# Attention, merge and expert entry handed to the engines in another order: a two-block layer on one core

### What is the reference?

```python
# Attention, merge and expert entry handed to the engines in another order: a two-block layer on one core
y_a = rwkv_out(...)                  # two-way scan over ctx and x, per-head group norm, gate
y_b = na_mixer(...)                  # 8 heads: q, k = rms_norm(.)*gain; window keys + all 256 ctx keys
x = x + m2 * ((sigmoid(g_a)*(y_a @ proj_a) + sigmoid(g_b)*(y_b @ proj_b)) @ w_out)
t = modulate(rms_norm(x), m3, m4)
scores = sigmoid(t @ router_w)       # 16 experts: best group of 4, then its top 2
x = x + m5 * sum_e gate[:, e] * ((silu(t @ w1[e]) * (t @ w3[e])) @ w2[e])
# Attention, merge and expert entry handed to the engines in another order: a two-block layer on one core
```

### What does the change do?

Attention: the gain is kept as a column (64 channels on partitions) and applied by ACT as it copies the transposed q and k out; the gain row's product on DVE goes, q is kept in one buffer and each head's logits contract over its own 64 partitions, so the zeros go too; logits use four banks and run three heads ahead; POOL masks the bias tile by tile, one before and one after its other preparations; four small gain DMAs move to the head of POOL's queue.

Mixer and merge: the attention side of the merge comes first. Panel NP0 is now proj_b; DVE makes its high part too, ahead of round 2. The transposes of yb, their copies and remainders stand between rounds 2 and 3. PE multiplies proj_b during the group norm, with the transposes of the mixer's tiles inside and behind it. proj_a is split behind that. Gates are loaded as soon as their place is free (after round 2 and after round 3), x and the modulation rows once the gates have landed.

Route and expert entry: the norm runs per tile as x1 comes in; the router's logits are made with the router's weights as stationary operand, 24 products of 256 columns, and its sigmoid is transposed back after w1 of expert 0; the split of n_w3(0) stands ahead of the router's choice on ACT and DVE; the constants of the second block are made inside experts 1, 2, 3 and 5.

```diff
     def att_pool(pool):
+        for i, g in enumerate((a["na_q_g"], a["na_k_g"])):
+            for half in range(2):
+                pool.dma_start(qg[64 * half:64 * half + 64, i:i + 1], g[0].unsqueeze(1)).then_inc(s_qg, 16)
...
         bias_rows(pool, 1)
+        bias_masks(pool, 1)
         rwkv_const_pool(pool)
+        bias_masks(pool, 0)
...
+    SB = (0, 1, 6, 7)
     def att_vector(dve):
...
             dve.tensor_tensor(zt, zt, bc(qk_rs[:, H * c:H * c + H], HD), ALU.mult)
-            dve.drain()
-            g = qg[:, 0 if c < NT else 1, :].unsqueeze(1).to_broadcast([P, H, HD])
-            dve.tensor_tensor(zt, zt, g, ALU.mult).then_inc(s_qn, 1)
...
     def att_scalar(act):
+            act.activation(dst, src, ACT.Copy, scale=g).then_inc(s_qTe, 1)
...
     def att_tensor(pe):
+        for n in range(NT * H + 4):
+            i = n
             if i < NT * H:
+                if i >= 4:
+                    pe.wait_ge(s_ex, i - 3)
+                hs = slice(64 * (h % 2), 64 * (h % 2) + 64)
+                pe.matmul(psum[:, SB[i % 4], :], qT[hs, h // 2, P * t:P * (t + 1)], kT[hs, h // 2, :],
                           start=True, stop=True).then_inc(s_S, 1)
+            i = n - 2
...
     def rwkv_vector(dve):
+        dve.wait_ge(s_raw[NP0 % NSLOT], 16 * (NP0 // NSLOT + 1))
+        dve.tensor_copy(WH[NP0 % NSLOT][:, :], RAW[NP0 % NSLOT][:, :]).then_inc(s_wh, 1)
         split_low(dve, NP0)
         chain_vector(dve, 2)
+        y_vector(dve, 0)
+        y_vector(dve, 1)
         chain_vector(dve, 3)
...
     def rwkv_scalar(act):
-        split_high(act, NP0)
         chain_scalar(act, 2)
+        y_scalar(act, 0)
+        y_scalar(act, 1)
         chain_scalar(act, 3)
...
+        split_high(act, NP0 + 1)
...
     def rwkv_tensor(pe):
         chain_tensor(pe, 2)
+        y_tensor(pe, 2)
+        y_tensor(pe, 3)
         chain_tensor(pe, 3)
...
     def merge_pool(pool):
+        for side in (1, 0):
+            pool.wait_ge(R["y"], 4 - 2 * side)
+            pool.dma_start(gt[side][:, :, :], gates_d[KT * side:KT * (side + 1)].rearrange("c p t -> p c t")
+                           ).then_inc(M["gt_in"], 16)
+        pool.wait_ge(M["gt_in"], 32)
         pool.dma_start(xres[:, :, :], a["x"][0].rearrange("(t p) d -> p t d", p=P)).then_inc(M["x_in"], 16)
...
+    def y_tensor(pe, j):
+        if j >= 2:
+            pe.wait_ge(R["mp"], 6)
+        else:
+            pe.wait_ge(R["done"], 2 - j)
...
     def merge_vector(dve):
+        low_part(dve, NP0 + 1, 0, 4)
+        low_part(dve, NP0 + 1, 1, 4)
+        y_vector(dve, 2)
+        low_part(dve, NP0 + 1, 2, 4)
+        y_vector(dve, 3)
+        low_part(dve, NP0 + 1, 3, 4)
...
     def merge_tensor(pe):
+        for side in (1, 0):
+            wh, wl = use_panel(pe, NP0 + 1 - side, 4)
+            pe.wait_ge(M["yL"], 4 - 2 * side)
             for c in range(KT):
...
+                if side == 1 and c == 5:
+                    pe.wait_ge(R["yE"], 4)
+                    y_tensor(pe, 1)
             pe.drain().then_inc(s_wdone, 1)
+            if side == 1:
+                y_tensor(pe, 0)
...
     def route_vector(dve):
+        x1_vector(dve, 1, 0)
+        norm2_vector(dve, 0, 1)
+        x1_vector(dve, 1, 1)
+        norm2_vector(dve, 0, 2)
+        norm2_vector(dve, 1, 1)
+        norm2_vector(dve, 1, 2)
         for j in range(4):
+            h2low_vector(dve, j)
+        split_low(dve, n_w3(0))
+        dve.wait_ge(M["scoT"], 1)
...
     def route_tensor(pe):
+        for k in range(KT):
+            i = three_pass(pe, psum[0:E, 4, 0:T], rwH[:, k, :], rwL[:, k, :], act2H[:, k, :], act2L[:, k, :],
+                           k == 0, k == KT - 1)
...
     def moe_vector(dve):
-        split_low(dve, n_w3(0))
...
             dve.drain().then_inc(M["acc"], 1)
+            if e in CONST2:
+                CONST2[e](dve)
...
+    CONST2 = {1: counts_vector, 2: masks_vector, 3: angles_vector, 5: cosines_vector}
...
     def moe_tensor(pe):
         moe_w1(pe, 0)
+        pe.wait_ge(M["sig"], 1)
+        for t in range(NT):
+            i = pe.transpose(psum[:, 6, E * t:E * (t + 1)], scoT[:, P * t:P * (t + 1)], ident[0:E, 0:E])
```

More of the change, by code:

```diff
@@ L496, in two_block_kernel @@
     attw = Region(act_off, 32 * KB)
-    qT = [attw.take(f"qT{i}", [P, H // 2, T]) for i in range(2)]
+    qT = attw.take("qT", [P, H // 2, T])
     kT = attw.take("kT", [P, H // 2, 2 * T])
@@ L567, in att_pool, with bias_masks @@
         bias_rows(pool, 1)
+        bias_masks(pool, 1)
         rwkv_const_pool(pool)
[L569 to L584, removed]
+        bias_masks(pool, 0)
+    def bias_masks(pool, t):
+        pool.wait_ge(s_bias[t], 16 * 2 * H)
+        for half in range(2):
+            b = bias[64 * half:64 * half + 64, t, :, :].rearrange("p h (a k) -> p (h a) k", a=4)
+            pool.affine_select(out=b[:, :, 0:48], in_=b[:, :, 0:48], compare_op=ALU.is_ge, fill=NEG,
+                               base=8 - 63, pattern=[[0, 32], [1, 48]], channel_multiplier=1)
+            pool.drain()
+            pool.affine_select(out=b[:, :, 16:64], in_=b[:, :, 16:64], compare_op=ALU.is_ge, fill=NEG,
+                               base=63 + 7 - 16, pattern=[[0, 32], [-1, 48]], channel_multiplier=-1)
+            pool.drain().then_inc(s_mask, 1)
     def heads(ap):
@@ L654, in att_scalar @@
             src = psum[:, b, :].rearrange("p (c n) -> p c n", c=4)
[L655 to L661, removed]
+            dst = qT[:, :, P * b:P * b + P] if b < NT else kT[:, :, P * (b - NT):P * (b - NT) + P]
+            g = qg[:, 0:1] if b < NT else qg[:, 1:2]
+            act.activation(dst, src, ACT.Copy, scale=g).then_inc(s_qTe, 1)
         for i in range(NT * H):
@@ L1555, in rwkv_sync @@
         sp.wait_ge(R["mp"], 4)
-        load_panel(sp, NP0, a["proj_a"][0].rearrange("(k p) n -> p k n", p=P))
+        load_panel(sp, NP0, a["proj_b"][0].rearrange("(k p) n -> p k n", p=P))
     act2H = Region(act_off, 8 * KB).take("act2_high", [P, KT, T], F32R)
@@ L1568, in two_block_kernel @@
     me2 = Region(after_front, 36 * KB)
-    yTH = me2.take("yT_high", [P, 2, H // 2, T], F32R)
-    yTL = me2.take("yT_low", [P, 2, H // 2, T], F32R)
-    gt = me2.take("gates", [P, 2, KT, T])
+    yTH, yTL, gt = [None, None], [None, None], [None, None]
+    for side in (1, 0):
+        yTH[side] = me2.take(f"yT_high{side}", [P, H // 2, T], F32R)
+        yTL[side] = me2.take(f"yT_low{side}", [P, H // 2, T], F32R)
+    for side in range(2):
+        gt[side] = me2.take(f"gates{side}", [P, KT, T])
     sc2 = me2.take("sc2", [P, D])
@@ L1601, in two_block_kernel @@
     gate = rtr.take("gate", [P, NT, E])
+    scoT = rtr.take("scoT", [E, T])
     n2st = stat[:, 64:80]
@@ L1699, in merge_tensor @@
-    def merge_tensor(pe):
-        for j in YJ:
-            if j < 2:
-                pe.wait_ge(R["done"], 2 - j)
-            src = yacc[:, j, :] if j < 2 else yb[:, j - 2, :]
-            for c in range(4):
-                i = pe.matmul(psum[:, j, P * c:P * (c + 1)], src[:, P * c:P * (c + 1)],
-                              (ident if j < 2 else flip)[:, :], start=True, stop=True)
-            i.then_inc(M["yT"], 1)
-        for side in range(2):
-            wh, wl = use_panel(pe, NP0 + side, 4)
-            if side == 0:
-                pe.wait_ge(M["yL"], 4)
+        x1_vector(dve, 0, 0)
@@ L2069, in moe_tensor @@
         moe_w1(pe, 0)
+        pe.wait_ge(M["sig"], 1)
+        for t in range(NT):
+            i = pe.transpose(psum[:, 6, E * t:E * (t + 1)], scoT[:, P * t:P * (t + 1)], ident[0:E, 0:E])
+        i.then_inc(M["scoT"], 1)
         for e in range(E):
@@ L2998, in _ @@
         route_scalar(act)
-        const2_scalar(act)
         moe_scalar(act)
```

198 lines of the change are left out of this document (98 added, 100 removed).

### What did one profiled run look like?

The page is one execution under the profiler, slowest core; times in us unless marked ns, Lnnn a source line. Parts: engine busy times, 40 slices in busy tenths (PEclk is TensorE's granted clock), DMA queues, the critical chain, the costliest instruction groups (busy, mean ns, idle before and its releaser), DMA issues.

```text
span 1975.5 us, 26699 instructions
## 1 busy us (share of the span) xinstructions
PE 1772.8 (90%) x11413; PEld 1527.0 (77%) x11413; DVE 1086.0 (55%) x1262; ACT 762.1 (39%) x838; POOL 184.7 (9%) x233
## 2 busy tenths in 40 slices
PE   6599988778567876999999999989999999999998
PEld 2378866556457776999999999977899987789996
DVE  5737636456543665555555555565555465664455
ACT  1223414443142313343343334356344455653434
POOL 0003341331230105000000000000000000000000
PEclk8699988796677878999999999999899999999999
DMA  8448530000331623455545545544345553335451
GB/s 288 167 175 283 182 59 1 6 20 4 78 85 43 247 86 126 173 177 201 177 172 193 190 171 187 197 158 147 111 154 192 178 196 138 128 134 197 172 204 73
DMA packets 150174, 289.72 MB, mean 147 GB/s; under 512 B 32334, under 2 KB 35485, under 8 KB 150056
## 3 DMA queue, kind: packets, MB, share of 16 engines
q1 hardware_dynamic: 135224, 270.47, 39.2%
q0 software_dynamic: 4896, 14.00, 2.3%
q10 hardware_dynamic: 9936, 3.54, 0.7%
HBM read 281.63 MB, written 6.37 MB: 146 GB/s over the span
## 4 chain that ended last, share of the span: by engine, by line
PE 78%; DVE 10%; ACT 4%; DVEq 3%; issue 2%; DMA 2%; ACTq 1%; POOLq 0%; POOL 0%; SPq 0%
PE psum L201 22%; PE psum L203 21%; PE psum L202 21%; DVE blk L1073 1%; PE psum L1363 1%; PE psum L1335 1%; PE psum L272 1%; PE psum L271 1%; DVE w_low L171 1%; PE psum L266 1%; PE psum L2776 1%; DMA gates<-gates_d 1%; PE psum L2800 1%; ACT w_high L166 1%; DVE outer L1070 1%
## 5 line engine op out<-in xcount | busy, mean ns | idle before, releaser
L171 DVE TENSOR_TENSOR w_low<-raw,w_high 128x4096 fp32r<-128x4096 f32 x106 | 468.5, 4420 | 329.4 <-ACT w_high L166 327.3
L166 ACT ACTIVATE w_high<-raw 128x4096 fp32r<-128x4096 f32 x108 | 390.3, 3615 | 274.0 <-DMA raw<-in_moe_w_dram 148.2
L201 PE MATMUL psum<-act_high,w_high 128*128 128x256 f32 (+1 forms) x1176 | 337.6, 287 | 16.2 <-DVE w_low L171 16.2
L202 PE MATMUL psum<-act_low,w_high 128*128 128x256 f32 (+1 forms) x1176 | 336.8, 286 | 0.0
L203 PE MATMUL psum<-act_high,w_low 128*128 128x256 f32 (+1 forms) x1176 | 336.6, 286 | 0.0
L201 PEld LDWEIGHTS psum<-act_high,w_high 128*128 128x128 f32 x1176 | 228.1, 194 | 21.5 <-DVE w_low L171 16.4
L202 PEld LDWEIGHTS psum<-act_low,w_high 128*128 128x128 f32 x1176 | 228.1, 194 | 1.2
L203 PEld LDWEIGHTS psum<-act_high,w_low 128*128 128x128 f32 x1176 | 228.0, 194 | 0.7
L203 PE MATMUL psum<-actA_high,w_low 128*128 128x256 f32 x512 | 144.9, 283 | 0.0
L202 PE MATMUL psum<-actA_low,w_high 128*128 128x256 f32 x512 | 144.9, 283 | 0.0
L201 PE MATMUL psum<-actA_high,w_high 128*128 128x256 f32 x512 | 144.8, 283 | 0.0
(11 more groups left out here) (490 smaller groups left out, 3187.2 us busy)
## 6 DMA issues: line engine op xcount, KB each, us to landing
raw<-in_moe_w_dram SPq DMA_DIRECT2D x48, 2048.0 KB, 8.3
raw<-in_w_in_dram SPq DMA_DIRECT2D x20, 2048.0 KB, 8.5
raw<-in_w_up_dram SPq DMA_DIRECT2D x16, 2048.0 KB, 8.7
raw<-in_w_down_dram SPq DMA_DIRECT2D x16, 2048.0 KB, 7.7
modw<-in_mod_w_dram SPq DMA_DIRECT2D x12, 2048.0 KB, 11.4
raw<-in_w_out_dram SPq DMA_DIRECT2D x6, 2048.0 KB, 8.5
raw<-in_w_gate_dram SPq DMA_DIRECT2D x4, 2048.0 KB, 7.9
gates_d<-gstage ACTq DMA_DIRECT2D x8, 256.0 KB, 6.5
```

The lines of the kernel that those rows point to most:

```text
L166: act.activation(WH[n % NSLOT][:, 0:elems], RAW[n % NSLOT][:, 0:elems], ACT.Copy).then_inc(s_wh, 1)
L171: dve.tensor_tensor(WL[n % NSLOT][:, 0:elems], RAW[n % NSLOT][:, 0:elems], WH[n % NSLOT][:, 0:elems].bitcast(F32), ALU.subtract).then_inc( ...
L201: pe.matmul(o, aH, wH, start=start, stop=False)
L202: pe.matmul(o, aH, wL, start=False, stop=False)
```

### How fast was the old version?

| | us |
|---|---|
| median of three timed runs (lowest, highest) | 1981.95 (1976.16, 1982.24) |
| the profiled execution, whole | 1977.24 |
| its span, first to last instruction | 1975.5 |
| PE busy, weight loads busy | 1772.8, 1527.0 |
| DVE, ACT, POOL busy | 1086.0, 762.1, 184.7 |
| last projections end, logits of head 0 begin | 282.6, 309.7 |
| round 2's first product with the joined blocks | 604.6 |
| y complete, product with w_out begins | 634.9, 678.7 |
| router's logits begin, w3 of expert 0 begins | 717.4, 757.2 |

### What happened to the run time?

Change in run time: -2.9%.

The changed kernel takes 1923.81 us (median of 4 runs, 1917.69 to 1924.6) against 1980.91 for the kernel before in the same comparison: ratio 0.9711, 95% interval 0.9688 to 0.9734. Forecast were 1926 and a range of 1906 to 1948. The profiled execution took 1917.69 with a span of 1915.9.

A forecast was written before the change was run, and what follows sets the result against it. TensorE was bound by four stalls: attention entry, before round 2, merge and norm in sequence, and between expert 0's w1 and w3. Terms summed to -55.7 us, from 1977.24 to 1921.5 profiled, hence a 1926 median; range 1906 to 1948.

The forecast's parts named there:

- Attention entry: From the copy of v to the first logits: fewer VectorE products and selects moved ahead bring logits at 298 instead of 309.74, -11.7 us.
- cover: Attention entry: GpSimd's bias selects, tile 1 before its other preparations and tile 0 behind, run while VectorE waits for the projections.
- Head loop: Attention's loop over 16 heads: about 0.2 us a head saved, less a microsecond to drain the longer pipeline, -2 us (0 to -4).
- Mixer: Rounds 2 and 3 up to y: gap closed -6.0, clock staying up -10.3, added yb transposes +2.1; together -14.2 us.
- lock rival: Mixer: GpSimd wins the port shared with VectorE each time, gap and lower clock stay, +4.1 instead of -14.2; 1944 us, chance 0.08.
- Merge: From y to w_out's start: proj_b's branch starts at once, w_out's load takes 11 us (8 to 14); -5.2 us (-2 to -9).
- Norm, router, w1 of expert 0: Behind w_out: router starts earlier, -4 us; its products become fewer, -4.5; w1 of expert 0, before at 0.80 clock, -1.
- Expert entry: w3 of expert 0 follows w1 without the stall; w1 of expert 1 comes after 14.3 us instead of 30.5, -16.2.
- Stop and go: Rival: clock falls in new gaps before w1 of expert 1 and in expert 1, 3 us each; 1938 us, chance 0.14.
- counts: Expert 1 makes the counts, 0.9 + 6.55 us, where VectorE has 4.5 to spare per expert: +3.1 us (0 to +4).
- Masks and angles fit: Masks and angles of experts 2 and 3, together 6.3 us, fit VectorE's spare time there and cost 0 each.
- slower rival: Lower clock, once granted in proj_b's branch or before, holds to the end of expert 0's w3; 2015 us, chance 0.02.

### Why was the prediction right, point by point?

**Attention entry**, -11.7 forecast, -13.5 measured. TensorE's transposes are the bound, as said; the clock rose after 16 of 48, sooner than assumed. (A rise midway, after 24, would have put their end at 296.4; the 297.3 of the prediction takes 32.) One cover failed without cost: GpSimd's selects of tile 0 and its next products did run beside VectorE (four products in 4.40 us, not 0.68 each).

**Head loop**, -2 forecast, 0.0 measured. The step that failed is "Half-height products stream as many columns, so I leave their time": they hold back the next weights, and TensorE's own 2.48 became the bound; at full height the gain is 3.4. That the same edit decides on the loop's clock the prediction didn't see.

**Mixer**, -14.2 forecast, -14.9 measured, by the terms as forecast: gap 6.4 (6.0), clock and added transposes 8.5 (8.2). The lock rival fell, since the copy did not have to wait for all of GpSimd's products. Each of the two waited for what the other had under way: in ten profiles the copy took 2.58 to 2.99, of which 2.14 or 2.15 lie behind the end of the GpSimd product that ran at its start; GpSimd's next product then took 3.13 instead of 1.27, and the low part 5.37 instead of 4.42. So these two engines delay each other where no semaphore joins them.

**Merge**, -5.2 forecast, -3.9 measured. The chain was right; w_out's load was mis-sized, 12.5 instead of 11. I had named x beside it and still put it below the 11.7 of before. The second profile of the changed kernel gives -5.0 with a load of 11.3, so the miss is no larger than the scatter of this stretch.

**Norm, router, w1 of expert 0**: -4, -4.5 and -1 forecast, -4.0, -4.3 and -2.5 measured; w1 ran at 1.00 throughout. The -4 is nearer than its working: the terms named there end at 711.6 and not at 713.4. Behind the transposes stood ACT's last copy (0.60) and VectorE's remainder (0.69), which they leave out.

**Expert entry**, -16.2 forecast, -16.0 measured; the run with w3 late puts 11.7 of it on that low part.

**Stop and go**, a rival at 0.14, came true in part: 1.7 behind the gap before w1 of expert 1, and 5.9 instead of 3.1 in the counts, where the gap was 3.08 as forecast and the clock added the rest. "Masks and angles fit" held (0.5). The clock's share belonged into the sum: whole for the first gap, and as a chance for the second.

**The slower rival** fell for this kernel, but the argument against it, that a lower stretch ends while TensorE is busy, does not hold in general: in three profiles of other kernels the lower clock lasted through the whole head loop.

**The sum.** The forecast stretches came to -51.0 instead of -55.7; -1.4 at the start, -1.6 in the mixer's earlier rounds and -5.7 in the end, which no run ties to the change, bring the profiled spans to -59.6. That the median lies within 2.2 us of the forecast is thus in part luck: a shortfall of 4.7 and a chance gain offset each other.

### What carries over to other kernels?

Where a gap on TensorE closes, count the lower clock behind it too: here 6 us of gap cost 16. Where gaps of 2 to 3 us arise, put their clock into the sum as a chance. When totals jump by more than an edit is worth, cut the traces at events and compare that stretch. Before halving a product's rows to save a clearing or a copy, run the loop at both heights.

### What did the runs show of the hardware beyond that?

- TensorE can stay at the lower clock for over 60 us while the profile counts it as busy (63.65 of 64.00 us at 0.50, above).
- A gap of 3.08 or 3.09 us at one place was followed by the lower clock in five of nine profiles (eight kernels), one of them only in part. A gap of 2.40 to 2.43 us at another place was followed by it in all eight profiles that have that gap.
- A copy of 128 x 4096 into the rounded form took VectorE 2.61 us, 2.14 of it behind the end of a GpSimd product; on ScalarE it takes 3.6.
